# Mixer two's output projection in two phases, the layer norm of its convolution two steps later

## The chip, the cores and the metric

The kernel runs on one core of a Trainium2 chip. The time is device microseconds (us) from the start to the end of one execution, and the median over several executions is what counts. PE is the matrix engine (TensorE), DVE the vector engine, ACT the scalar engine, SP the engine that issues the weight transfers, POOL the general engine, which does nothing in this part. PSUM has eight banks of 128 x 512 float32 values, called `ps[0]` to `ps[7]`; PE writes its sums there.

## The reference, cut to what matters

The program is two transformer blocks on 256 tokens of width 1024. The change lies in mixer two, the first sublayer of the second block:

```python
def head_group_mixer(h, positions, w_in, conv_w, conv_b, conv_ln_w, conv_ln_b, ret_gn_w, w_out):
    proj = h @ w_in
    ca, cb, rq, rk, rv, rg = jnp.split(proj, cuts, axis=-1)
    y_conv = conv_module(ca, cb, conv_w, conv_b, conv_ln_w, conv_ln_b)
    y = retention(rq, rk, rv, positions)
    ...                                   # group norm of y over each head
    y_ret = jax.nn.silu(rg) * y.reshape(B, S, RET_HEADS * RET_DV)
    merged = jnp.concatenate([y_conv, y_ret], axis=-1).astype(h.dtype)
    return merged @ w_out

def conv_module(a, b, conv_w, conv_b, ln_w, ln_b):
    u = a * jax.nn.sigmoid(b)
    y = lax.conv_general_dilated(...) + conv_b      # 31 taps, one filter per channel, 512 channels
    mu = jnp.mean(yf, axis=-1, keepdims=True)
    var = jnp.mean(jnp.square(yf - mu), axis=-1, keepdims=True)
    yn = (yf - mu) * lax.rsqrt(var + EPS) * ln_w + ln_b
    return jax.nn.silu(yn)
```

After it come `h + ...`, an RMS norm, and a cross-attention whose query projection is `xq_w` and whose keys are `mem_n @ xkv_w[:, :1024]`. Everything is float32.

## The kernel before

**Tiles and precision.** Activations lie transposed: a tile is 128 channels by 256 tokens. A weight matrix is cut into strips of 128 output channels; a strip is eight 128 x 128 tiles, one for each 128 input channels, and is one transfer of 512 KB into one of four slots of `raw` (the ring). To keep float32 accuracy with fast matmuls, each strip is split: ACT rounds it into `whi` (`split_hi`, L368) and DVE subtracts to get `wlo` (`split_lo`, L379). Activations are split in the same way. A product is then whi times high, whi times low, wlo times high. Two forms exist in `strip`: three matmuls of 256 columns each (L401, L402, L403), or, where high and low lie side by side, one of 512 columns and one of 256 (L405, L406); the second form leaves its sum in two halves of a bank, which the reader adds. Splits run three strips ahead of the matmuls (`LEAD`).

**Order of work.** Every engine runs its own list of instructions in the order in which the program wrote it; semaphores tie them. `PHASES` lists the strips: `mixb` (20 strips, mixer two's input projection), `memk` (8 strips, the keys of the cross-attention), `wo2` (8 strips, mixer two's output projection), `xq` (8 strips, the queries), and others. `mixb` and `memk` are one loop of 28 steps q = 0 to 27 on each of PE (`pe_mixb`), ACT (`act_mixb`) and DVE (`dve_mixb`). At step q PE multiplies strip q and then does small matmuls of the retention and of the norms; DVE reads the finished strip from its bank (L1560, L1548, L1569), does the vector work of the retention, splits strip q+3 and then does some taps of the convolution. The `memk` strips (q = 20 to 27) aren't split; they are multiplied as plain float32 (L1288).

**The convolution** has 4 channel tiles and 31 taps: 124 DVE instructions that add a shifted and scaled tile into `cy` (4 of L1490, 120 of L1494). `taps_before(q)` deals them out: 5 in each of the steps 4 to 19 and 11 in each of the steps 20 to 23. `LN0 = 24` is the step before which all are done.

**The layer norm over `cy`** follows in the steps 25 to 27: PE sums the channels after strip 25 (L1329, waits for all taps), DVE subtracts the mean (L1533), ACT squares (L1441), PE sums the squares after strip 26 (L416 on `csq`), ACT takes the root (L1444), DVE inverts it (L1522), PE spreads it over the partitions after strip 27 (L423 on `col_inv`), DVE scales (L1537), ACT applies silu (L1451) and rounds (L1455), DVE makes the low part (L1541). The result is the tiles 4 to 7 of `oz2`; the retention's output is its tiles 0 to 3 (`z_lo`, L1606). The semaphores are `conv_step`, `ln_mu`, `ln_cen`, `ln_sq`, `ln_var`, `ln_sd`, `ln_r`, `ln_bc`, `ln_n`, `c_hi` and `c_lo`.

**The output projection** `wo2` has one strip per output tile, in the 512 plus 256 form, ring of four banks. `late=4` in `pe_residual` makes its first two strips start with the retention's four input tiles each and take the convolution's four tiles afterwards; the other six take all eight in turn. DVE adds each output tile to the residual `res` in two instructions (L712, L715), ACT makes the high part of `x` (L470) and a square for the next norm (L475), DVE the low part (L490) and the sum of squares (L485). `xq` starts right behind and needs the eight tiles of `x` one after the other; after its first strip PE sums the squares (L416 on `sqsum`).

Of the kernel before, what the change touches and what calls it, by code (L numbers as in the profile page):

```python
# [26 lines left out]
ALU = mybir.AluOpType  # L27
ACT = mybir.ActivationFunctionType
# [36 lines left out]
    ("mixb", 20, KT, 20, 3), ("memk", KT, KT, KT, 3), ("wo2", KT, KT, KT, 4),  # L65
# [31 lines left out]
def build(nc, io):  # L97
# [12 lines left out]
    with ctx:  # L110
# [528 lines left out]
        halves = {"wo": 0, "f2out": KT, "wo2": 2 * KT, "xo": 3 * KT, "down": 4 * KT}  # L639
# [633 lines left out]
        def pe_mixb(pe):  # L1273
            for q in range(STEPS):
# [49 lines left out]
                if q == LN0 + 1:  # L1324

                    pe.wait_ge(conv_step, 4 * TAPS)
                    pe.wait_ge(ra_dec, HEADS)
                    for t in range(4):
                        mm = nc.tensor.matmul(ps[4][:, 0:NX], ones[:, :], cy[:, t, :], start=t == 0, stop=t == 3)  # L1329
                    mm.then_inc(ln_mu, 1)  # L1330
                if q == LN0 + 2:
                    for t in range(4):
                        pe.wait_ge(ln_sq, t + 1)
                        mm = token_sums(ps[5], csq[:, t, :], blocks(NX), one_col, t == 0, t == 3)
                    mm.then_inc(ln_var, 1)
                if q == LN0 + 3:
                    pe.wait_ge(ln_r, 1)
                    spread(ps[5][:, P:], col_inv[:, 2, :], blocks(NX)).then_inc(ln_bc, 1)
# [60 lines left out]
        def act_mixb(act):  # L1399
            for q in range(STEPS):  # L1400
# [37 lines left out]
                if q == LN0 + 2:  # L1438
                    for t in range(4):
                        act.wait_ge(ln_cen, t + 1)  # L1440
                        nc.scalar.activation(csq[:, t, :], cy[:, t, :], ACT.Square).then_inc(ln_sq, 1)  # L1441
                if q == LN0 + 3:
                    act.wait_ge(ln_var, 1)
                    nc.scalar.activation(col_root[:, 2, 0:2], ps[5][:, 0:2], ACT.Sqrt, bias=epsc[:, 0:1],  # L1444
                                         scale=1.0 / CONV).then_inc(ln_sd, 1)
            act_conv_out(act)
# [49 lines left out]
        def dve_mixb(dve):  # L1496
            for q in range(STEPS):
# [689 lines left out]
```

## Time and profile before

| what | value |
|---|---|
| median of 3 runs | 1011.83 us (1011.17 to 1014.35) |
| the profiled execution's own time | 1014.66 us |
| its span, first to last instruction | 1012.8 us |
| PE busy | 988.3 us (98%) |
| DVE busy | 698.1 us (69%) |
| ACT busy | 507.3 us (50%) |
| chain that ended last, by engine | PE 78%, DVE 13%, ACT 3%, issue 3%, DMA 3% |
| chain, by line | L401, L402, L403 18% each; L405 12%; L406 6%; DVE cy L1494 3%; DVE wlo L379 3% |
| DMA | 172.82 MB, mean 171 GB/s |

A share of the span is an average over many stages. The mixer's 28 steps, its output projection and the first strip of the queries lie between 595 and 737 us, and the rows further down are from there. Where a row ends with a bracket, it is the time that the engine sat idle before the instruction and what released it. An instruction's start is more certain than its end for PE, whose matmuls overlap.

### The profile page before, as it was taken

What the parts mean: (1) busy time and instruction counts of PE and PEld (TensorE: products, weight loads), DVE (VectorE), ACT (ScalarE), POOL (GpSimd) and SP (SyncE); (2) the same over time, 40 slices, a digit from 0 to 9 for tenths busy, and PEclk for the clock granted to TensorE, in tenths of its full rate; (3) what the DMA queues carried; (4) which work ended last, traced back from release to release, by engine and by line L of the source; (5) the groups of instructions that cost most, each with busy time, mean ns of one, the idle gap of its engine ahead of it and who ended that gap; (6) DMA issues with size and microseconds to landing.
All of it is one profiled execution on the core that took longest, in us unless ns stands there. A gap on an engine that the chain in (4) does not pass through costs nothing.

```text
span 1012.8 us, 19909 instructions
## 1 busy us (share of the span) xinstructions
PE 988.3 (98%) x7365; PEld 930.8 (92%) x7365; DVE 698.1 (69%) x1267; ACT 507.3 (50%) x820; POOL 37.0 (4%) x53
## 2 busy tenths in 40 slices
PE   9999999999999999999999999899999999999996
PEld 8999999998988898999998899787899899998885
DVE  6766665554687779666675659987865588885553
ACT  6544444464466556654554466332664465544441
POOL 4500000020010000000000000000000000000000
PEclk9999999999999999999999999999999999999998
DMA  7655575447643345555566564313654356555561
GB/s 255 197 176 179 173 229 171 144 128 250 223 140 126 106 144 187 188 186 186 183 220 191 174 237 159 125 64 104 209 166 129 109 180 204 185 190 190 181 190 45
DMA packets 46028, 172.82 MB, mean 171 GB/s; under 512 B 5434, under 2 KB 6226, under 8 KB 45456
## 3 DMA queue, kind: packets, MB, share of 16 engines
q1 hardware_dynamic: 44352, 163.20, 49.5%
q0 software_dynamic: 1472, 8.76, 2.7%
q8 instruction: 40, 0.66, 0.3%
q14 instruction: 20, 0.16, 0.0%
q10 hardware_dynamic: 144, 0.03, 0.0%
HBM read 170.90 MB, written 3.77 MB: 172 GB/s over the span
## 4 chain that ended last, share of the span: by engine, by line
PE 78%; DVE 13%; ACT 3%; issue 3%; DMA 3%; SPq 0%; DVEq 0%; ACTq 0%
PE bank L401 18%; PE bank L402 18%; PE bank L403 18%; PE bank L405 12%; PE bank L406 6%; DVE cy L1494 3%; DVE wlo L379 3%; DMA raw<-in_w_mix 2%; ACT whi L368 1%; PE bank L1288 1%; DVE x L490 1%; DVE res L715 1%; PE bank L1680 1%; PE bank L1657 1%; PE bank L894 1%
## 5 line engine op out<-in xcount | busy, mean ns | idle before, releaser
L401 PE MATMUL bank<-x,whi 128*128 128x256 f32 (+1 forms) x1464 | 419.4, 286 | 2.6 <-DVE x L490 1.7
L402 PE MATMUL bank<-x,whi 128*128 128x256 f32 (+1 forms) x1464 | 414.8, 283 | 0.0
L403 PE MATMUL bank<-x,wlo 128*128 128x256 f32 (+1 forms) x1464 | 413.7, 283 | 0.0
L379 DVE TENSOR_TENSOR wlo<-raw,whi 128x1024 fp32r<-128x1024 f32 (+1 forms) x285 | 359.8, 1266 | 21.4 <-ACT whi L368 21.4
L368 ACT ACTIVATE whi<-raw 128x1024 fp32r<-128x1024 f32 (+1 forms) x285 | 309.1, 1087 | 112.9 <-PE bank L403 62.1
L401 PEld LDWEIGHTS bank<-x,whi 128*128 128x128 f32 x1464 | 275.9, 188 | 11.2 <-issue 4.8
L403 PEld LDWEIGHTS bank<-x,wlo 128*128 128x128 f32 x1464 | 276.3, 189 | 0.0
L402 PEld LDWEIGHTS bank<-x,whi 128*128 128x128 f32 x1464 | 275.8, 188 | 0.2
L405 PE MATMUL bank<-hid,whi 128*128 128x512 f32 x432 | 152.7, 396 | 0.0
L406 PE MATMUL bank<-hid,wlo 128*128 128x256 f32 x432 | 121.8, 282 | 0.0
L405 PEld LDWEIGHTS bank<-hid,whi 128*128 128x128 f32 x432 | 81.2, 188 | 19.5
L406 PEld LDWEIGHTS bank<-hid,wlo 128*128 128x128 f32 x432 | 81.1, 188 | 0.0
L470 ACT ACTIVATE x<-res,gains 128x256 fp32r<-128x256 f32 (+2 forms) x48 | 24.4, 514 | 83.2 <-DVE res L715 54.3
L599 ACT ACTIVATE hid<-hd 128x272 f32 (+3 forms) x44 | 18.7, 425 | 86.6 <-DVE hd L629 86.6
L712 DVE SCALAR_TENSOR_TENSOR res<-bank,res 128x256 f32<-128x256 f32 (+1 forms) x40 | 16.8, 421 | 60.0 <-PE bank L406 60.0
L401 PE MATMUL bank<-hid,whi 128*128 128x272 f32 x176 | 50.7, 288 | 0.0
L403 PE MATMUL bank<-hid,wlo 128*128 128x272 f32 x176 | 50.5, 287 | 0.0
L402 PE MATMUL bank<-hid,whi 128*128 128x272 f32 x176 | 50.5, 287 | 0.0
L1494 DVE SCALAR_TENSOR_TENSOR cy<-glu,convw,cy 128x256 f32<-128x256 f32 x120 | 49.3, 479 | 0.0
L405 PE MATMUL bank<-oz,whi 128*128 128x512 f32 x128 | 45.7, 399 | 0.8 <-DVE oz L1541 0.8
L626 DVE TENSOR_TENSOR tu<-bank,rstd 128x272 f32<-128x272 f32 (+1 forms) x44 | 19.0, 432 | 36.9 <-PE bank L403 36.9
L622 DVE TENSOR_TENSOR tg<-bank,rstd 128x272 f32<-128x272 f32 (+1 forms) x44 | 19.0, 432 | 32.1 <-PE bank L403 29.9
(277 smaller groups left out, 1191.5 us busy)
## 6 DMA issues: line engine op xcount, KB each, us to landing
raw<-in_w_f2in SPq DMA_DIRECT2D x44, 512.0 KB, 3.5
raw<-in_w_f1in SPq DMA_DIRECT2D x42, 512.0 KB, 3.5
raw<-in_w_mix SPq DMA_DIRECT2D x35, 512.0 KB, 3.9
raw<-in_w_up SPq DMA_DIRECT2D x32, 512.0 KB, 3.5
raw<-in_w_down SPq DMA_DIRECT2D x32, 512.0 KB, 4.0
raw<-in_w_f1out SPq DMA_DIRECT2D x16, 704.0 KB, 4.2
raw<-in_w_f2out SPq DMA_DIRECT2D x16, 704.0 KB, 4.2
raw<-in_w_mixb SPq DMA_DIRECT2D x20, 512.0 KB, 3.5
```

The lines of the kernel that those rows point to most:

```text
L368: nc.scalar.activation(whi[:, s, 0:tiles * P], raw[:, s, 0:tiles * P], ACT.Copy).then_inc(w_hi, 1)
L379: nc.vector.tensor_tensor(wlo[:, s, 0:tiles * P], raw[:, s, 0:tiles * P], whi[:, s, 0:tiles * P], ALU.subtract).then_inc(w_lo, 1)
L401: nc.tensor.matmul(out, whi[:, s, w], hi, start=first, stop=False)
L402: nc.tensor.matmul(out, whi[:, s, w], lo, start=False, stop=False)
L403: mm = nc.tensor.matmul(out, wlo[:, s, w], hi, start=False, stop=last)
L405: nc.tensor.matmul(out, whi[:, s, w], both, start=first, stop=False)
L406: mm = nc.tensor.matmul(out[:, 0:NX], wlo[:, s, w], hi, start=False, stop=last)
L470: nc.scalar.activation(x_tile(0, m, full), res_tile(m, full), ACT.Copy, scale=gain(n, m)).then_inc(x_hi, 1)
L599: nc.scalar.activation(hid(0, u, width), hd[:, 0:width], ACT.Copy).then_inc(f["hhi"], 1)
L622: nc.vector.tensor_tensor(tg[:, 0:width], out, rstd[:, 0:width], ALU.mult).then_inc(acc_free, 1)
L626: nc.vector.tensor_tensor(tu[:, 0:width], out, rstd[:, 0:width], ALU.mult).then_inc(acc_free, 1)
L1494: nc.vector.scalar_tensor_tensor(cy[:, t, :], src, w, cy[:, t, :], ALU.mult, ALU.add).then_inc(conv_step, 1)
```

## The change

Four things change together.

1. **The projection runs in two phases.** The weights of `wo2` are packed anew: strip j of 0 to 3 holds, for the two output tiles 2j and 2j+1, the four weight tiles of the retention; strip j of 4 to 7 holds, for the output tiles 2(j-4) and 2(j-4)+1, those of the convolution. A bank now holds two output tiles side by side, and four banks hold all eight. PE runs strips 0 to 3 for all banks (first phase, waits only for `z_lo`), and then 4 to 7 (second phase, waits for `c_lo`). Each tile takes three matmuls of 256 columns (L1638, L1639, L1640 in the new file).
2. **The residual takes two tiles at once**: one DVE instruction on 128 x 512 (L1662) in place of four on 128 x 256, and only after strips 4 to 7.
3. **The layer norm moves by two steps**: `LN0` is 26. The sum comes after strip 27, the sum of squares after the projection's strip 0, the spread after its strip 1, and DVE's scaling, ACT's silu and the low parts lie beside strips 2 and 3.
4. **The taps are dealt out anew**: 4 in each of the steps 4 to 19 and 10 in each of the steps 20 to 25.

The pieces of `pe_mixb`, `act_mixb` and `dve_mixb` for the layer norm become functions of a step (`pe_layer_norm` and so on) and are otherwise as they were.

```diff
-    ("mixb", 20, KT, 20, 3), ("memk", KT, KT, KT, 3), ("wo2", KT, KT, KT, 4),
+    ("mixb", 20, KT, 20, 3), ("memk", KT, KT, KT, 3), ("wo2", KT, KT, HALF, 4),
...
-        TAPS_EARLY, TAPS_LATE = 5, 11
+        TAPS_EARLY, TAPS_LATE = 4, 10
         RET0 = 13
         MEM0 = 4
-        LN0 = 24
+        LN0 = 26
...
+        def pe_layer_norm(pe, step):
+            if step == 1:
+
+                pe.wait_ge(conv_step, 4 * TAPS)
+                pe.wait_ge(ra_dec, HEADS)
+                for t in range(4):
+                    mm = nc.tensor.matmul(ps[4][:, 0:NX], ones[:, :], cy[:, t, :], start=t == 0, stop=t == 3)
+                mm.then_inc(ln_mu, 1)
+            if step == 2:
+                for t in range(4):
+                    pe.wait_ge(ln_sq, t + 1)
+                    mm = token_sums(ps[5], csq[:, t, :], blocks(NX), one_col, t == 0, t == 3)
+                mm.then_inc(ln_var, 1)
+            if step == 3:
+                pe.wait_ge(ln_r, 1)
+                spread(ps[5][:, P:], col_inv[:, 2, :], blocks(NX)).then_inc(ln_bc, 1)
...
+        def pe_wo2(pe):
+            for j in range(KT):
+                second, u = j // HALF, j % HALF
+                s = (oc + j) % RING
+                pe.wait_ge(w_lo, splits(oc + j))
+                out = ps[banks[ogrp + u]] if second else start_group(pe, ogrp, 1, u, 0)
+                for half in range(2):
+                    own = out[:, half * NX:(half + 1) * NX]
+                    for t in range(HALF):
+                        k = HALF * second + t
+                        if u == 0 and half == 0:
+                            pe.wait_ge(c_lo if second else z_lo, t + 1)
+                        w = slice((HALF * half + t) * P, (HALF * half + t + 1) * P)
+                        opens = not second and half == 0 and t == 0
+                        nc.tensor.matmul(own, whi[:, s, w], oz2[:, k, 0, :], start=opens, stop=False)
+                        nc.tensor.matmul(own, whi[:, s, w], oz2[:, k, 1, :], start=False, stop=False)
+                        mm = nc.tensor.matmul(own, wlo[:, s, w], oz2[:, k, 0, :], start=False,
+                                              stop=second == 1 and half == 1 and t == HALF - 1)
+                mm.then_inc(pe_done, 1)
+                pe_layer_norm(pe, STEPS + j - LN0)
+
+        def act_wo2(act):
+            for j in range(KT):
+                split_hi(act, oc, 1, j, LEAD)
+                act_layer_norm(act, STEPS + j - LN0)
+                if j >= HALF:
+                    act.wait_ge(acc_free, ogrp + j - HALF + 1)
+                    for half in range(2):
+                        act_prep(act, N_XATT, 2 * (j - HALF) + half, False, True, par=half)
+
+        def dve_wo2(dve):
+            def pair(t):
+                return res[:, t:t + 2, :].rearrange("p m (s t) -> p m s t", s=2)[:, :, :, 0:P]
+
+            for j in range(KT):
+                u = j - HALF
+                if u >= 0:
+                    dve.wait_ge(pe_done, oc + j + 1)
+                    nc.vector.tensor_tensor(pair(2 * u), ps[banks[ogrp + u]][:, :].rearrange(
+                        "p (m s t) -> p m s t", m=2, s=2), pair(2 * u), ALU.add).then_inc(acc_free, 1)
+                dve_layer_norm(dve, STEPS + j - LN0)
+                if u < HALF - 1:
+                    split_lo(dve, oc, 1, j, LEAD)
+                if u >= 0:
+                    for half in range(2):
+                        dve_prep(dve, N_XATT, 2 * u + half, False)
+                        dve_square(dve, N_XATT, 2 * u + half, False, half)
+                if u == HALF - 1:
+                    split_lo(dve, oc, 1, j, LEAD)
...
-    arrays["w_wo2"] = strips(np.roll(a["w_out_2"], CONV, axis=0))
+    w = strips(np.roll(a["w_out_2"], CONV, axis=0)).reshape(HALF, 2, P, 2, HALF * P)
+    arrays["w_wo2"] = w.transpose(3, 0, 2, 1, 4).reshape(KT, P, KT * P)
```

How the instructions stand now, at the three places that matter. On DVE, the last `memk` steps before: `km` is the read of a strip at the start of a step, `cy<-glu` are taps, `wlo` is a split, and `cy<-bank` is the subtraction of the mean.

```order
L1569 TENSOR_TENSOR km<-bank,memr 128x256 [waits pe_done]
L1592 RECIPROCAL col_inv<-col_root 128x4 [waits gn_bc,gn_sd]
L1606 TENSOR_TENSOR oz_107<-zt,oz_107 128x256 [waits z_hi]
L1569 TENSOR_TENSOR km<-bank,memr 128x256 [waits pe_done]
L1596 SCALAR_TENSOR_TENSOR yr<-yr,vecs,bank 128x256 [waits gn_bc]
L1602 TENSOR_TENSOR zt<-yr,rg 128x256 [waits z_lo,rg_done,gn_n]
L379 TENSOR_TENSOR wlo<-raw,whi 128x1024 [waits w_hi]
L1533 SCALAR_TENSOR_TENSOR cy<-bank,cy 128x256 [waits ln_mu]
```

The same steps, 24 and 25, after the change, up to the subtraction of the mean:

```order
L1580 TENSOR_TENSOR km<-bank,memr 128x256 [waits pe_done]
L1603 RECIPROCAL col_inv<-col_root 128x4 [waits gn_bc,gn_sd]
L1617 TENSOR_TENSOR oz_107<-zt,oz_107 128x256 [waits z_hi]
L1500 SCALAR_TENSOR_TENSOR cy<-glu,convw,cy 128x256 [waits conv_step] x10
L1580 TENSOR_TENSOR km<-bank,memr 128x256 [waits pe_done]
L1607 SCALAR_TENSOR_TENSOR yr<-yr,vecs,bank 128x256 [waits gn_bc]
L1613 TENSOR_TENSOR zt<-yr,rg 128x256 [waits z_lo,rg_done,gn_n]
L379 TENSOR_TENSOR wlo<-raw,whi 128x1024 [waits w_hi]
L1500 SCALAR_TENSOR_TENSOR cy<-glu,convw,cy 128x256 [waits conv_step] x10
L1580 TENSOR_TENSOR km<-bank,memr 128x256 [waits pe_done]
L1617 TENSOR_TENSOR oz_107<-zt,oz_107 128x256 [waits z_hi]
L379 TENSOR_TENSOR wlo<-raw,whi 128x1024 [waits w_hi]
```

Two blocks of ten taps now stand in steps 24 and 25, the second behind a split. On PE, the layer norm before and the start of the projection:

```order
L1329 MATMUL bank<-cy,ones 128x256 x3
L1288 MATMUL bank<-mem,raw 128x256 [waits acc_free,w_in1]
L1288 MATMUL bank<-mem,raw 128x256 x7
L416 MATMUL bank<-ones,csq 128x1 [waits ln_sq]
...
L1288 MATMUL bank<-mem,raw 128x256 [waits acc_free,w_in2]
L1288 MATMUL bank<-mem,raw 128x256 x7
L423 MATMUL bank<-ident,col_inv 128x128 [waits ln_r]
L423 MATMUL bank<-ident,col_inv 128x128
L405 MATMUL bank<-oz_107,whi 128x512 [waits z_lo,acc_free,w_lo]
L406 MATMUL bank<-oz_107,wlo 128x256
```

And after, from the end of strip 27 on:

```order
L1288 MATMUL bank<-mem,raw 128x256 x7
L1332 MATMUL bank<-cy,ones 128x256 [waits ra_dec,conv_step]
L1332 MATMUL bank<-cy,ones 128x256 x3
L1638 MATMUL bank<-oz_107,whi 128x256 [waits z_lo,acc_free,w_lo]
...
L416 MATMUL bank<-ones,csq 128x1 [waits ln_sq]
...
L423 MATMUL bank<-ident,col_inv 128x128 [waits ln_r]
L423 MATMUL bank<-ident,col_inv 128x128
L1638 MATMUL bank<-oz_107,whi 128x256 [waits acc_free,w_lo]
```

All `memk` strips now stand before the sum, and a whole strip of the projection between each of the norm's pieces. On DVE, one output tile of the projection before (`res<-bank` is the residual's sum, `x` the low part, `sqsum` the sum of squares):

```order
L712 SCALAR_TENSOR_TENSOR res<-bank,res 128x2x128 [waits pe_done]
L715 SCALAR_TENSOR_TENSOR res<-bank,res 128x2x128 [waits res_half]
L379 TENSOR_TENSOR wlo<-raw,whi 128x1024 [waits w_hi]
L490 SCALAR_TENSOR_TENSOR x_52<-res,gains,x_52 128x256 [waits x_hi]
L485 TENSOR_TENSOR sqsum<-sqsum,sq 128x256 [waits sq_added,sq_ready]
```

And the last two strips of the projection after:

```order
L1662 TENSOR_TENSOR res<-bank,res 128x4x128 [waits pe_done]
L379 TENSOR_TENSOR wlo<-raw,whi 128x1024 [waits w_hi]
L490 SCALAR_TENSOR_TENSOR x_52<-res,gains,x_52 128x256 [waits x_hi]
L485 TENSOR_TENSOR sqsum<-sqsum,sq 128x256 [waits sq_added,sq_ready]
L490 SCALAR_TENSOR_TENSOR x_52<-res,gains,x_52 128x256 [waits x_hi]
L485 TENSOR_TENSOR sqsum<-sqsum,sq 128x256 [waits sq_added,sq_ready]
L1662 TENSOR_TENSOR res<-bank,res 128x4x128 [waits pe_done]
L490 SCALAR_TENSOR_TENSOR x_52<-res,gains,x_52 128x256 [waits x_hi]
L485 TENSOR_TENSOR sqsum<-sqsum,sq 128x256 [waits sq_added,sq_ready]
L490 SCALAR_TENSOR_TENSOR x_52<-res,gains,x_52 128x256 [waits x_hi]
L485 TENSOR_TENSOR sqsum<-sqsum,sq 128x256 [waits sq_added,sq_ready]
```

Each of the last four strips brings work for two tiles; the tiles 6 and 7 of `x` both come behind the last strip.

## Rows read from the trace of the kernel before

**Rows 1.** Stretches: length, PE, PEld, DVE, ACT, POOL busy (x instructions), PEclk, DMA, GB/s.

```profile
615.00:655.00 40.00, 35.98 (x292) 33.72 (x291) 39.76 (x86) 17.78 (x28) 0.00 (x0) 1.00 0.40 131
695.00:705.00 10.00, 8.32 (x40) 7.03 (x40) 6.29 (x17) 3.83 (x7) 0.00 (x0) 0.83 0.18 52
```

**Rows 2.** PE's waits, 590 to 760 us: us in total, times, longest.

```profile
PE bank L1319 <- DVE tu L1560: 1.3, 1, 1.3
PE bank L1319 <- ACT v L1431: 0.8, 1, 0.8
...
PE bank L1310 <- DVE qr L1548: 0.4, 1, 0.4
```

**Rows 3.** PE by time, steps 10 and 12: start, us, instruction, idle before.

```profile
626.78 0.50 PE L416 MATMUL bank<-ones,msq 128*128 128x1 f32 x4
627.14 0.68 PE L1310 MATMUL bank<-qr,swap 128*128 128x256 f32 x2
...
634.40 0.50 PE L416 MATMUL bank<-ones,msq 128*128 128x1 f32 x4
635.64 0.67 PE L1310 MATMUL bank<-qr,swap 128*128 128x256 f32 x2 [0.74 <-DVE hd L1514]
```

**Rows 4.** DVE by time, end of step 12 and start of step 13.

```profile
640.45 1.22 DVE L379 TENSOR_TENSOR wlo<-raw,whi 128x1024 fp32r<-128x1024 f32 x1
641.58 2.06 DVE L1494 SCALAR_TENSOR_TENSOR cy<-glu,convw,cy 128x256 f32<-128x256 f32 x5
643.56 0.42 DVE L1560 TENSOR_TENSOR tu<-bank,rstd 128x256 f32<-128x256 f32 x1
```

**Rows 5.** DVE by time, steps 20 to 25.

```profile
672.68 0.42 DVE L1569 TENSOR_TENSOR km<-bank,memr 128x256 f32<-128x256 f32 x1 [1.17 <-PE bank L1288]
...
696.12 0.42 DVE L1569 TENSOR_TENSOR km<-bank,memr 128x256 f32<-128x256 f32 x1
...
698.25 1.22 DVE L379 TENSOR_TENSOR wlo<-raw,whi 128x1024 fp32r<-128x1024 f32 x1
```

**Rows 6.** PE by time, from strip 24 to the first strip of the queries.

```profile
687.78 7.15 PE L1288 MATMUL bank<-mem,raw 128*128 128x256 f32 x32
696.68 0.66 PE L1379 MATMUL bank<-ident,col_inv 128*64 128x128 f32 x8 [1.75 <-DVE col_inv L1592]
697.27 3.40 PE L1329 MATMUL bank<-cy,ones 128*128 128x256 f32 x8
700.46 3.94 PE L1288 MATMUL bank<-mem,raw 128*128 128x256 f32 x16
704.24 1.84 PE L416 MATMUL bank<-ones,csq 128*128 128x1 f32 x16
...
710.24 0.43 PE L423 MATMUL bank<-ident,col_inv 128*128 128x128 f32 x2 [0.59 <-DVE col_inv L1522]
710.42 0.48 PE L405 MATMUL bank<-oz,whi 128*128 128x512 f32 x1
...
714.25 0.51 PE L405 MATMUL bank<-oz,whi 128*128 128x512 f32 x1 [0.77 <-DVE oz L1541]
...
734.14 0.28 PE L401 MATMUL bank<-x,whi 128*128 128x256 f32 x1
...
736.96 0.50 PE L416 MATMUL bank<-ones,sqsum 128*128 128x1 f32 x4
```

**Rows 7.** ACT by time, the squares of the layer norm.

```profile
701.16 1.41 ACT L1441 ACTIVATE csq<-cy 128x256 f32<-128x256 f32 x4 [1.41 <-DVE cy L1533]
```

**Rows 8.** DVE by time, the work behind a tile of the projection.

```profile
728.19 0.48 DVE L490 SCALAR_TENSOR_TENSOR x<-res,gains,x 128x256 fp32r<-128x256 f32 x1
728.59 0.42 DVE L485 TENSOR_TENSOR sqsum<-sqsum,sq 128x256 f32<-128x256 f32 x1
```

**Rows 9.** A 128 x 512 read of a bank: ns least, median, most; first and last start.

```profile
L1768 DVE TENSOR_TENSOR oz<-bank,oz x4: 684/688/692, 783.4 to 799.7; 128x512 fp32r<-128x512 f32 x4
```

**Rows 10.** Weight loads by form, 595 to 745 us: count, busy us, mean ns.

```profile
L401 PEld LDWEIGHTS bank<-x,whi 128*128 128x128 f32 x177 | 33.3, 188 | 0.5 <-issue 0.2
```

More of the change, by code:

```diff
@@ L1323, in pe_mixb @@
                     pe_retention(pe, q - RET0)
[L1324 to L1338, printed above, removed]
+                pe_layer_norm(pe, q - LN0)
+        def pe_layer_norm(pe, step):
[13 more added lines that the diff above has]
+                spread(ps[5][:, P:], col_inv[:, 2, :], blocks(NX)).then_inc(ln_bc, 1)
         def pe_retention(pe, r):
@@ L1437, in act_mixb, with act_layer_norm @@
                     act_retention(act, q - RET0)
[L1438 to L1446, printed above, removed]
+                act_layer_norm(act, q - LN0)
+        def act_layer_norm(act, step):
+            if step == 2:
+                for t in range(4):
+                    act.wait_ge(ln_cen, t + 1)
+                    nc.scalar.activation(csq[:, t, :], cy[:, t, :], ACT.Square).then_inc(ln_sq, 1)
+            if step == 3:
+                act.wait_ge(ln_var, 1)
+                nc.scalar.activation(col_root[:, 2, 0:2], ps[5][:, 0:2], ACT.Sqrt, bias=epsc[:, 0:1],
+                                     scale=1.0 / CONV).then_inc(ln_sd, 1)
+                act_conv_out(act)
         def act_conv_out(act):
@@ L1519, in dve_mixb @@
                     nc.vector.reciprocal(col_inv[:, 0, 0:2], col_root[:, 0, 0:2]).then_inc(m_inv, 1)
-                if q == LN0 + 3:
-                    dve.wait_ge(ln_sd, 1)
-                    nc.vector.reciprocal(col_inv[:, 2, 0:2], col_root[:, 2, 0:2]).then_inc(ln_r, 1)
                 if q >= RET0:
@@ L1606, in dve_retention @@
                 nc.vector.tensor_tensor(oz2[:, t, 1, :], zt[:, t % 2, :], oz2[:, t, 0, :], ALU.subtract).then_inc(z_lo, 1)
+        oc, ogrp = first["wo2"]
+        def pe_wo2(pe):
[18 more added lines that the diff above has]
+                pe_layer_norm(pe, STEPS + j - LN0)
@@ L1990, in _ @@
             act_mixb(act)
-            act_residual(act, "wo2", N_XATT, False, 1)
+            act_wo2(act)
             act_xattn(act)
@@ L2061, in _ @@
             pe_mixb(pe)
-            pe_residual(pe, "wo2", 1, NX, pair_rhs(oz2),
-                        lambda k: pe.wait_ge(z_lo, k + 1) if k < 4 else pe.wait_ge(c_lo, k - 3), late=4)
+            pe_wo2(pe)
             pe_xattn(pe)
```

35 lines of the change are left out of this document (21 added, 14 removed).

## The prediction, made before the changed kernel ran

> **What bounds the kernel now.** I read the page first: PE is busy for 98% of the span, and the chain that ended last is PE for 78% and DVE for 13%, with the convolution's taps as the largest DVE line. So time is to be had only where PE stands still, or runs at the lower clock. Then the stretches, to see where DVE is full: from 615 to 655 us DVE is busy for 39.76 of 40 us and PE idle for 4.0 [rows 1]. Then PE's waits: in the steps 9 to 15 there are five that DVE ends, the longest 1.3, 0.7 and 0.4 us, and one of 0.8 us that ACT ends [rows 2, 3]; the five are 4.0 - 0.8 = 3.2 us together. Last, PE by time around the layer norm: 1.75 us of waiting before 696.68, 0.59 before 710.24, 0.77 before 714.25 [rows 6]. That makes 6.3 us of idle PE that DVE causes. The granted clock is 0.83 on average from 695 to 705 us [rows 1]; as it has two levels, 1.2 and 2.4 GHz, that is 3.4 us at 1.2 GHz and costs 1.7 us. It came after the wait of 1.75 us. The waits of 0.4 to 1.3 us from 615 to 655 us lie in a stretch with a granted clock of 1.00 [rows 1, 2].
>
> **The early steps: fewer taps.** A tap costs (643.56 - 641.58) / 5 = 0.396 us of DVE's time [rows 4]. Each of the steps 4 to 19 loses one, 6.3 us in all. DVE is full there, so what it reads for PE comes earlier by 0.4 us more with each step: 2.4 us by step 10, 4.0 us by step 14. PE gets back its waits there, and no more. How much is a wait? In step 12 the matmul L1310 starts 1.24 us after the sums before it, in the unstalled step 10 it is 0.36 us [rows 3]; the wait cost 0.88 us, the idle time says 0.74. With 0.14 us more for each, the five waits are 3.2 + 0.7 = 3.9 us. The wait for ACT stays: PE spreads, ACT copies twice, PE goes on, and nothing of it depends on taps. Bounds: 3.2 (idle alone) to 4.1 us. I take 3.9. From step 16 to strip 20 PE was never idle, so it simply runs 3.9 us earlier.
>
> **The late steps: more taps.** Now the end of the last tap. DVE begins step 20 when PE hands over strip 20 (it had been idle for 1.17 us), at 672.68 - 3.9 = 668.8 us. From there to the end of the 44 late taps took 696.12 - 672.68 = 23.4 us [rows 5]. Now there are 60 late taps: 16 x 0.396 = 6.3 us more. And DVE's other work of the steps 24 and 25, which stood behind the last tap, now stands in front of it: from 696.12 to the end of the split begun at 698.25, 1.1 us long, is 3.3 us, of which 0.2 was a wait that falls away: 3.1 us [rows 4, 5]. Sum: 668.8 + 23.4 + 6.3 + 3.1 = 701.6 us.
>
> PE meanwhile: strips 24 and 25 ended at 687.78 + 7.15 = 694.93, now 691.0. The reciprocal that it waited for (1.75 us) is ready at 691.1, since DVE's step 24 begins at 696.12 - 3.9 - 4 x 0.396 = 690.6 [rows 5]. Then 0.6 us for L1379 and the strips 26 and 27 at 7.15 / 2 = 3.6 us each: 698.8 us [rows 6]. There PE stands until the last tap, 2.9 us, and nothing else is queued that could run: the projection's first phase, ready to go, stands behind the sum on PE's in-order list. This is the new wait.
>
> **From the sum to the queries.** The sum took 700.46 - 697.27 = 3.2 us, at the low clock. The 64 tiles of the projection take 0.355 us each, as the 56 tiles from 714.25 to 734.14 did (19.9 us): 22.7 us. The sums of squares take 1.7 us (1.84 less the overlap with what follows), the spread 710.42 - 710.24 = 0.2 [rows 6]. The three-matmul form: a query strip, 24 matmuls of 256 columns from 734.14 to 736.96, is 0.353 us for each tile [rows 6], so I book no difference.
>
> What hides in these strips: the subtraction and the squares ended at 701.16 + 1.41 = 702.6, 2.1 us after the sum [rows 6, 7], and strip 0 is 2.8 us long. Root and reciprocal are one small instruction each behind the sums of squares, and PE asks for them a strip later. From the spread to the first low part it was 714.25 - 710.24 = 4.0 us; PE asks for it 5.9 us after the spread, behind strips 2 and 3. So the waits of 0.59 and 0.77 us fall away with about 2 us to spare each. Behind ACT's wait for the sums of squares are queued the high parts of strips 5 to 7, needed only 9 us later, and SP's loads of strips 4 to 7 wait for the splits of strips 0 to 3, some 10 us ahead of need.
>
> **The handover to the queries.** This is a loss. A tile of DVE's work behind a strip was 0.8 (two reads) + 1.1 (split) + 0.4 + 0.3 [rows 4, 8]. Now a strip brings two tiles: one read on 128 x 512, which the trace doesn't show on `res`; its nearest row is 0.69 us, 0.6 with overlap [rows 9], and at most the two old reads, 0.8. I take 0.6. The step is 0.6 + 1.1 + 2 x (0.4 + 0.3) = 3.2 us against 2.8 us of PE; over strips 5 and 6 DVE falls 0.75 us behind. Then come, all behind the last strip, the read (0.7), ACT's high part (0.5) and DVE's low part (0.5) of tile 6, while PE has six tiles of the first query strip to do, 2.1 us: it waits 0.5 us, and for tile 7, whose high part stands behind a square on ACT, another 0.4. I take 0.9 us; bounds 0 and 2.0.
>
> **The sum.** From the last tap: 0.1 (semaphore) + 3.2 + 22.7 + 1.7 + 0.2 + 0.9 + 2.8, and 0.2 for the rest of the low clock in the work behind, is 31.8 us. First query strip done at 701.6 + 31.8 = 733.4, against 736.96: 3.5 us earlier. Nothing behind it changes, and it is bound by PE as before. Checked the other way: 3.9 + 1.75 + 0.59 + 0.77 gained, 2.9 + 0.9 lost, is 3.2.
>
> The clock: I have booked the same low stretch as before, since the wait is longer (2.9 against 1.75 us). It may be absent, 1.7 us better, or reach on for as long again, 1.7 us worse. The Trainium skill (TensorE: Matmul & The Clock Gate, Part 1) says that the gate is half open by default and that only TensorE's activity keeps it open; by that rule one wait of 2.9 us is worse than five small ones, and the trace agrees, with its only low stretch in the mixer behind the longest wait.
>
> The profiled execution took 1014.66 us, 1.9 more than its span; the median of the runs is 2.8 us lower. Some of these runs may not have had the low stretch that the profile shows, while a 2.9 us wait is surer to bring one. For that I take 0.3 us off: 3.2 us in place of 3.5. On the profiled time that is 1011.5, on the median 1011.83 - 3.2 = 1008.6 us.
>
> **Rivals.**
> *The clock stays up, or DVE catches up sooner* (chance 0.13). The wait falls so that no low stretch follows it, as none followed the 1.3 us wait. Then 3.2 + 1.7 = 4.9 us: 1006.9. Against it: 1.75 us sufficed before.
> *The handover and the norm cost more* (0.17). If DVE meets each PE strip late, if ACT's squares stand before the high parts, and if the low clock lasts, then up to 1.1 + 1.7 us go: 1009.8 to 1011.4, say 1010.5. For it: DVE has 3.2 us of work per 2.8 us strip, a margin below zero.
> *The taps are only put off* (0.05). If the early waits hang on something else than the taps (ACT, or the rotation's own chain on DVE), PE stays where it was at step 20, and the last tap ends at 705.5: the sum gives 737.3, 0.4 us slower: 1012.2. It decides as soon as less than 0.4 us comes back early. Against it: rows 2 and 3 name DVE, and DVE is full.
> *The narrower matmuls show their weight loads* (0.03), in the 64 tiles of the projection: three loads per tile in place of two, each 0.188 us [rows 10]. Were the third one bare, 64 x 0.188 = 12.0 us: 1020.6, clearly slower. It decides from 3.2 / 64 = 0.05 us per tile on. Against it: the query strip does just this at 0.353 us per tile [rows 6], with loads of the same length under it.
>
> The Trainium skill (TensorE: Matmul & The Clock Gate, Back-to-back issue gap) gives sustained spacings of 81 ns for 128 columns and 131 ns for 512, spacing set by load and matmul together. An estimate from that page, with some 97 ns for 256 columns, makes the old pair 0.23 us and the new triple 0.29, 4 us slower over 64 tiles, which would eat the whole gain. The trace has 0.355 and 0.353, and I go by it.
>
> **Chances and range.** Forecast 0.60, with its own range of 1007.4 to 1009.8; the rivals 0.13, 0.17, 0.05, 0.03; others 0.02. What a measurement of this kernel can tell from no change is 0.3%, 3.0 us, so the forecast lies at the border: half of it (0.35) and the first rival (0.13) and a little of the rest are faster, 0.50 in all; slower are the weight loads, the others and a small part of the put-off taps, 0.06; within it 0.44. The range that holds 8 in 10: 1006.4 to 1011.3.
>
> **What would show it.** Right: PE's five waits on DVE in steps 9 to 15 gone and only ACT's 0.8 left; L1332 starting 2.5 to 3.3 us after the end of strip 27, its releaser a tap, at about 701.6 us; no wait at `ln_sq`, `ln_r`, `c_lo`; two waits of some 0.4 us at tiles 6 and 7 of the first query strip; triples at 0.353 us. Wrong: waits left in the early steps, a wait before L1332 under 1 or over 4 us, a second low stretch, or triples over 0.36 us.

## The result, and the profile after

The changed kernel took 1010.87 us (median of 22 runs, 1008.07 to 1014.69), the kernel before 1013.44 us in 22 runs beside it (1011.01 to 1016.79): a ratio of 0.9981, 95% interval 0.9972 to 0.9990. In a second comparison, with 12 and 23 runs, it was 0.9990 (0.9975 to 1.0004), an interval that includes no change. It is a little faster: the ratio of the first comparison means 1.9 us (interval 1.0 to 2.8), the means there are 2.1 us apart and the medians 2.6, where 3.2 were forecast.

The profiled execution of the changed kernel took 1014.69 us with a span of 1012.8, by chance the same as the one of before (1014.66 and 1012.8). From its page: busy times, then the chain's shares.

```profile
span 1012.8 us, 20024 instructions
PE 988.7 (98%) x7429; PEld 935.0 (92%) x7429; DVE 694.1 (69%) x1255; ACT 507.8 (50%) x820; POOL 36.5 (4%) x53
PE 81%; DVE 10%; DMA 3%; issue 3%; ACT 2%; SPq 0%; DVEq 0%; ACTq 0%
```

Equal spans don't mean that nothing happened. Executions also vary ahead of the change: the mixer's first PE instruction starts at 594.63 us in the one of before and at 597.85 in the other, and between 593.28 and 597.85 in the twelve profiles of this case. A stretch of low clock there explains 1.7 us of that at most, and the rest stays open. The stretch from there to the end of the first query strip is what the change touches: 594.63 to 736.96, 142.33 us, before [rows 6], and 597.85 to 736.91, 139.06 us, after. That is 3.27 us less. From that point on to the last residual both take 265.90 us: nothing is given back later.

PE's waits of the changed kernel, 590 to 760 us (total, times, longest). Where five waits for DVE stood [rows 2], with three more around the norm [rows 6], there are these:

```profile
PE bank L1332 <- DVE cy L1500: 2.8, 1, 2.8
PE bank L1319 <- ACT v L1434: 0.8, 1, 0.8
PE bank L401 <- DVE x L490: 0.5, 1, 0.5
PE bank L1382 <- DVE col_inv L1603: 0.2, 1, 0.2
```

Its stretches, columns as in rows 1: the early steps, ten microseconds around the new wait, and within them the part at the low clock.

```profile
615.00:655.00 40.00, 39.15 (x322) 37.19 (x321) 39.76 (x84) 18.85 (x31) 0.00 (x0) 1.00 0.43 151
700.00:710.00 10.00, 7.21 (x33) 6.17 (x32) 10.00 (x21) 3.71 (x7) 0.00 (x0) 0.83 0.60 216
705.98:709.40 3.42, 3.42 (x15) 3.07 (x14) 3.42 (x8) 1.68 (x4) 0.00 (x0) 0.50 0.52 169
```

DVE is as full as before in the early steps (39.76 us), but PE's idle time there is 0.85 us where it was 4.0 [rows 1]. PE by time, from strips 26 and 27 to the queries (start, us, instruction, idle before):

```profile
694.92 7.17 PE L1288 MATMUL bank<-mem,raw 128*128 128x256 f32 x32
704.88 2.77 PE L1332 MATMUL bank<-cy,ones 128*128 128x256 f32 x8 [2.79 <-DVE cy L1500]
707.09 0.78 PE L1638 MATMUL bank<-oz,whi 128*128 128x256 f32 x1
708.09 0.41 PE L1638 MATMUL bank<-oz,whi 128*128 128x256 f32 x1
...
711.14 1.84 PE L416 MATMUL bank<-ones,csq 128*128 128x1 f32 x16
712.84 0.36 PE L1638 MATMUL bank<-oz,whi 128*128 128x256 f32 x1
...
715.75 0.38 PE L423 MATMUL bank<-ident,col_inv 128*128 128x128 f32 x2
...
717.04 0.28 PE L1638 MATMUL bank<-oz,whi 128*128 128x256 f32 x1
717.40 0.28 PE L1638 MATMUL bank<-oz,whi 128*128 128x256 f32 x1
...
732.95 0.29 PE L401 MATMUL bank<-x,whi 128*128 128x256 f32 x1
...
735.72 0.39 PE L401 MATMUL bank<-x,whi 128*128 128x256 f32 x1 [0.48 <-DVE x L490]
...
736.45 0.38 PE L401 MATMUL bank<-x,whi 128*128 128x256 f32 x1
...
736.91 0.50 PE L416 MATMUL bank<-ones,sqsum 128*128 128x1 f32 x4
```

The new wait is there, 2.79 us long, and it ends with the last tap. One tile of the projection is 717.40 - 717.04, 0.353 us on average. The low clock (705.98 to 709.40) covers the second half of the sum and more than half of the first strip: 707.09 - 704.88 = 2.2 us for the sum, 711.14 - 707.09 = 4.05 us for a strip that takes 712.84 to 715.75, 2.9 us, at the full clock.

### The profile page after: what moved, and what is told of

Same layout as the page of the kernel before. It is cut to its first block, busy times and chain, and to the rows that moved or that the text cites. A ratio compares the mean times of both kernels' runs of the same rounds, so it can differ in the third digit from the quotient of the medians.

```text
span 1012.8 us, 20024 instructions
## 1 busy us (share of the span) xinstructions
PE 988.7 (98%) x7429; PEld 935.0 (92%) x7429; DVE 694.1 (69%) x1255; ACT 507.8 (50%) x820; POOL 36.5 (4%) x53
## 4 chain that ended last, share of the span: by engine, by line
PE 81%; DVE 10%; DMA 3%; issue 3%; ACT 2%; SPq 0%; DVEq 0%; ACTq 0%
PE bank L401 19%; PE bank L402 19%; PE bank L403 19%; PE bank L405 10%; PE bank L406 5%; DVE cy L1500 2%; DMA raw<-in_w_mix 2%; DVE wlo L379 2%; DVE x L490 1%; ACT whi L368 1%; PE bank L416 1%; DVE res L715 1%; PE bank L1743 1%; PE bank L1720 1%; DVE sqsum L485 1%
## 5 line engine op out<-in xcount | busy, mean ns | idle before, releaser
L712 DVE SCALAR_TENSOR_TENSOR res<-bank,res 128x256 f32<-128x256 f32 (+1 forms) x32 | 13.5, 421 | 59.0 <-PE bank L406 59.0
L596 ACT ACTIVATE sg<-tg 128x272 f32<-128x272 f32 (+1 forms) x44 | 18.7, 425 | 33.3 <-DVE tg L622 33.2
```

The costliest lines, as they stand in the source:

```text
L596: nc.scalar.activation(sg[:, 0:width], tg[:, 0:width], ACT.Silu).then_inc(f["silu"], 1)
```

## Why a profile and a median disagreed

The prediction took 3.5 us off the stretch, and 3.27 came off. But the medians fell by less, and from a higher start. A second profile of the changed kernel (r_after), with 12 timed runs, looks at how much two executions differ.

> The changed kernel again, beside the kernel before on one chip, to split the difference by the clock that each run lists (span times twice the missing share of the clock is the time at 1.2 GHz; the span less half of it is what it would take at 2.4 GHz). Theory A (the work is 3.2 to 3.5 us shorter, as in the profiles, and the clock takes part of it back): without the clock's share 3.4 us less than before, time at 1.2 GHz some 1 to 2 us more than before, in all 0.998. Theory B (part of the gain is lost to something later in the program in the timed runs): the time at 1.2 GHz is the same in both, and the rest differs by 2 us only.

It measured 1011.75 us, ratio 0.9990 (0.9975 to 1.0004). In its profile the same wait stands, and nothing behind it is slow. PE by time, then two stretches:

```profile
702.44 1.99 PE L1332 MATMUL bank<-cy,ones 128*128 128x256 f32 x8 [2.79 <-DVE cy L1500]
704.09 0.47 PE L1638 MATMUL bank<-oz,whi 128*128 128x256 f32 x1
```

```profile
700.00:710.00 10.00, 7.56 (x58) 7.35 (x59) 8.84 (x19) 5.10 (x9) 0.00 (x0) 1.00 0.68 227
240.00:244.00 4.00, 3.55 (x17) 3.58 (x18) 3.08 (x5) 2.41 (x6) 0.51 (x1) 0.57 0.09 24
```

The sum takes 704.09 - 702.44 = 1.65 us here and 2.2 there. The stretch of the change is 137.49 us, 1.6 less than in the first profile. So behind the same wait of 2.79 us there is a stretch of 3.4 us at 1.2 GHz in one execution and none in another. The same goes for a place at 240 or 262 us, far ahead of the change: six of the twelve profiles of this case have such a stretch there, these three among them.

This asks for statistics, and each timed run has them: it lists its span and its mean granted clock. With two levels, the time at 1.2 GHz is 2 x (1 - clock) x span, and clock x span is what the run would take at 2.4 GHz throughout, if PE were the limit all the time; below it is called the work. The clock is listed to three decimals, so one run's time at 1.2 GHz is known in steps of 2 us. And not all of that time costs something: each profile ends with 4.9 to 8.2 us at 1.2 GHz in which PE has next to nothing left to do. In the kernel before:

```profile
1004.90:1012.80 7.90, 1.35 (x6) 0.86 (x5) 2.71 (x6) 0.26 (x1) 0.00 (x0) 0.50 0.38 133
```

Both kernels end alike, so this adds scatter to the differences and should cancel in their means. These are the means of the difference to the kernel before on the same chip, with two standard errors (for the changed kernel its 34 runs of both comparisons against 46 runs of the kernel before on two chips, since the 22 of the first comparison have no clock listed; their mean differs by 2.1 us as well):

| kernel | median, us | ratio (95%) | mean difference, us | of it work | time at 1.2 GHz |
|---|---|---|---|---|---|
| changed, both comparisons | 1010.87, 1011.75 | 0.9981, 0.9990 | -2.1 ± 0.7 | -3.3 ± 0.6 | +1.9 ± 1.3 |
| e1 old taps | 1017.66 | 1.0030 (1.0013 to 1.0048) | +3.3 ± 1.4 | +1.1 ± 0.9 | +3.9 ± 2.6 |
| e2 fill the wait | 1010.97 | 0.9971 (0.9957 to 0.9986) | -3.0 ± 1.1 | -2.1 ± 1.2 | -1.9 ± 2.7 |
| e4 taps alone | 1016.58 | 1.0036 (1.0022 to 1.0050) | +3.8 ± 1.2 | +0.8 ± 1.1 | +5.9 ± 2.3 |
| e5 before, filled | 1014.62 | 0.9996 (0.9984 to 1.0009) | -0.1 ± 1.0 | +0.4 ± 0.9 | -1.0 ± 2.6 |
| e6 taps in the gaps | 1009.68 | 0.9951 (0.9932 to 0.9970) | -4.5 ± 1.1 | -5.5 ± 1.0 | +1.7 ± 2.0 |
| e7 and squares first | 1007.11 | 0.9942 (0.9920 to 0.9964) | -5.6 ± 1.5 | -5.4 ± 1.2 | -0.8 ± 2.1 |
| e8 and wide sums | 1005.67 | 0.9930 (0.9910 to 0.9950) | -7.1 ± 0.9 | -6.5 ± 1.0 | -1.1 ± 2.7 |
| e9 old taps, squares first | 1012.98 | 0.9990 (0.9978 to 1.0001) | -1.2 ± 1.1 | -0.7 ± 1.0 | -1.4 ± 1.8 |
| e10 wide sums alone | 1010.93 | 0.9969 (0.9954 to 0.9984) | -2.9 ± 1.4 | -2.7 ± 1.1 | -0.3 ± 2.5 |

The first line holds the likely answer. The work is 3.3 us shorter, which the two profiles show as well (the stretch at 2.4 GHz is 140.65 us in e5 below, with the kernel before's own order, and 137.49 in r_after: 3.2 less). The changed kernel spends 1.9 us more at 1.2 GHz, half of which, 1.0 us, is lost if PE is the limit there. The error of that share is 0.6 us, and it comes from a comparison across chips: the kernel before itself has means of 9.2, 9.8 and 11.5 us at 1.2 GHz on three chips. On one chip alone (the 12 runs beside r_after) it is 3.1 ± 2.0 us. So a larger share of low clock is likely and not shown.

And the start was off. The three runs shown had a median of 1011.83; the 22 have 1013.44, and three more sets on three chips 1014.16, 1013.37 and 1013.88. The three runs are the first three of those 22, and their median was 1.6 us below that of all.

## Experiments

**e2 and e5: does the wait cost more than its length?** In e2 PE does twelve matmuls of 128 columns whose result nobody uses in the wait of 2.8 us; in e5 the kernel before does seven in its wait of 1.75 us.

```diff
             if step == 1:
-
+                for _ in range(12):
+                    nc.tensor.matmul(ps[6][:, 0:P], ones[:, :], ones[:, :], start=True, stop=True)
                 pe.wait_ge(conv_step, 4 * TAPS)
```

> The changed kernel with 12 extra matmuls of 128 columns (some 2.5 us, their result unused) on PE ahead of its 2.8 us wait for the last tap. Theory A, that the wait draws a stretch of 3.4 to 3.6 us at 1.2 GHz in nearly every run and this is what eats part of the gain: no low stretch between 700 and 712 us, L1332 at full speed, 1.6 us faster than the changed kernel, some 4.2 us (0.41%) faster than before in the timed runs. Theory B, that the clock is not what the timed runs lose: the profile may be faster, the timed runs are like the changed kernel's, 0.9981 of before.

> The kernel before with 7 extra matmuls of 128 columns (some 1.5 us, result unused) on PE ahead of its 1.75 us wait after strip 25. Theory A says that the shorter wait of the kernel before draws a low stretch in only some of its runs: then filling it gains less than filling the wait of the changed kernel does, 0.3 to 1.0 us in the mean. If it is drawn in every run: 1.6 us faster than before (0.16%). Theory B (the clock plays no part in timed runs): no change, within 0.2 us.

PE by time in e2: no idle time is left before the sum, and it runs at the full clock (704.19 - 702.54 = 1.65 us).

```profile
699.59 2.84 PE L1329 MATMUL bank<-ones 128*128 128x128 f32 x24
702.54 1.99 PE L1333 MATMUL bank<-cy,ones 128*128 128x256 f32 x8
704.19 0.47 PE L1639 MATMUL bank<-oz,whi 128*128 128x256 f32 x1
```

Its stretch is 137.49 us, just that of r_after: the filling neither costs nor gains work. Its time at 1.2 GHz is less than the kernel before's in the mean (-1.9 ± 2.7), where the changed kernel's is more (+1.9 ± 1.3). It fits a wait that pulls down the clock in some of the runs, but 0.9 us between e2 and the changed kernel is no more than the errors, and e2's gain of 3.0 us falls short of the 4.2 expected. e5 gains nothing in the timed runs (-0.1 ± 1.0), where 1.7 us would have gone if each run of the kernel before had the low stretch that its profile shows behind the wait of 1.75 us. So not every run has it. Two profiles further down say the same: in e1 and e9 that wait is back, and the clock behind it stays at 1.00. PE's wait, then the stretch, first in e1 and then in e9:

```profile
696.55 0.66 PE L1382 MATMUL bank<-ident,col_inv 128*64 128x128 f32 x8 [1.75 <-DVE col_inv L1603]
695.00:712.00 17.00, 14.30 (x89) 12.89 (x90) 10.28 (x20) 6.54 (x11) 0.00 (x0) 1.00 0.55 188
...
695.51 0.66 PE L1382 MATMUL bank<-ident,col_inv 128*64 128x128 f32 x8 [1.76 <-DVE col_inv L1603]
695.00:712.00 17.00, 16.49 (x110) 15.28 (x111) 10.53 (x20) 7.38 (x11) 0.00 (x0) 1.00 0.55 192
```

The low stretch follows the wait of 1.75 us in one of three profiles, and the wait of 2.79 us in two of three (the first profile and e10 below, and not r_after). That the longer wait meets one more often fits these numbers, but they are too few to show it. The prediction had booked the stretch for both kernels, with 0.3 us for the difference.

**e1, e4, e9: the parts alone.** e1 is the changed kernel with the old dealing of the taps (5 and 11), e4 the kernel before with `TAPS_EARLY, TAPS_LATE = 4, 15`.

> The changed kernel with the old dealing of the taps: 5 in each of the steps 4 to 19, 11 in each of the steps 20 to 23 (LN0 stays 26, so the steps 24 and 25 have none). My theory: the early waits of 3.9 us come back, as does the 1.75 us wait for the group norm's reciprocal after strip 25; no wait stands before the layer norm's sum, since the last tap is done two steps ahead; only the waits of 0.59 and 0.77 us are gone and the handover costs 0.5. So 0.9 us less than the kernel before, 2.4 us more than the changed kernel as the profiles have it. Rival, that the two-phase projection and the later norm bring the gain and the taps are incidental: about as fast as the changed kernel, and PE's waits in the steps 9 to 15 absent also here.

> The kernel before with the taps alone changed: 4 in each of the steps 4 to 19 and 15 in each of the steps 20 to 23, layer norm and projection as before. My theory: PE comes to strip 25 3.9 us earlier, and then waits for DVE, whose last tap ends at 672.7 - 3.9 + 23.4 + 6.3 = 698.5 us in place of 696.1: 2.4 us slower than before, PE's wait before L1379 8 us long in place of 1.75, with a longer low stretch, so up to 4 us slower. Rival, that fewer early taps are worth 3.9 us by themselves: some 2 to 4 us faster than before.

e4 shows why the taps need the later norm. PE's waits are below; what the early steps gain is waited off around the end of the taps, 2.07 and 3.89 us before two groups of transposes where one wait of 8 us had been expected:

```profile
PE bank L1379 <- DVE col_inv L1592: 6.0, 2, 3.9
PE bank L1319 <- ACT v L1431: 0.8, 1, 0.8
```

Its profile has a low stretch of 3.4 us behind the first of them and one of 6.8 us that begins in the second:

```profile
680.00:690.00 10.00, 7.93 (x37) 6.31 (x36) 10.00 (x27) 0.68 (x2) 0.00 (x0) 0.83 0.18 63
690.00:705.00 15.00, 11.11 (x46) 8.95 (x45) 11.74 (x30) 4.36 (x8) 0.00 (x0) 0.77 0.20 70
```

The timed runs have 5.9 us more at 1.2 GHz: of the loss of 3.8 us about 3.0 (5.9 / 2) is clock and 0.8 ± 1.1 is work. This is the clearest case of waits that cost clock. e1 went against its expectation, +3.3 us where a small gain had been forecast. The cause, which e9 then tests, stands in ACT's rows, then PE's:

```profile
708.60 1.06 ACT L368 ACTIVATE whi<-raw 128x1024 fp32r<-128x1024 f32 x1 [3.25 <-DMA raw<-in_w_wo]
709.56 1.32 ACT L1447 ACTIVATE csq<-cy 128x256 f32<-128x256 f32 x4
```

```profile
710.01 1.95 PE L416 MATMUL bank<-ones,csq 128*128 128x1 f32 x16 [1.15 <-ACT csq L1447]
```

In `act_wo2` the split of the projection's strip 3 stands ahead of the squares. Where the sum comes earlier than in the changed kernel, the weights of that strip haven't landed: ACT waits 3.25 us for a transfer, with squares behind it whose input DVE begins to deliver at 706.52, PE waits 1.15 us, and behind the sums of squares the clock is low from 712.9 to 716.3. e9 is e1 with the squares ahead of that split:

```diff
             for j in range(KT):
+                if j == 0:
+                    act_layer_norm(act, STEPS + j - LN0)
                 split_hi(act, oc, 1, j, LEAD)
-                act_layer_norm(act, STEPS + j - LN0)
+                if j:
+                    act_layer_norm(act, STEPS + j - LN0)
```

> The changed kernel with the old dealing of the taps (5 and 11), as in e1, and with ACT's squares of the layer norm ahead of the split of the projection's strip 3, as in e7. Theory: e1 was 3.3 us slower than the kernel before because the squares stood behind a split whose weights landed late (1.2 us of waiting before the sums of squares, and a low stretch behind it) and because the waits for taps were back. With the squares ahead, the 1.2 us and the low stretch behind the sums of squares go: some 1.5 to 3 us less than e1, about level with the kernel before (-0.5 to +1.5 us), and its stretch from the mixer's start to the end of the first query strip comes from 142.9 to about 141 us. Rival: the early waits alone cost it; then it stays within 1 us of e1, at +2.5 or more.

It came out at -1.2 ± 1.1 us, 4.5 ± 1.8 less than e1, where 1.5 to 3 were expected; its stretch is 140.0 us against 142.9, and that 2.9 is the wait of 1.15 and the low clock of 1.7. The rest of the 4.5 is within the error. The rival, that the early waits alone cost e1 its time, falls. The five early waits for DVE are all in e9's profile. So in timed runs the projection in two phases and the later norm bring about 1 us without the new dealing, and the new dealing about another; each has an error as large as itself. The profiles at the full clock split the work more sharply: 140.65 us (e5, the old order), 140.00 (e9), 137.49 (r_after). The projection and the norm are worth 0.65 us of it, the new dealing 2.5.

**e6 to e8: is the wait needed?** DVE isn't full everywhere. In the changed kernel it sits idle for 1.50, 0.38, 0.82 and 1.71 us before the instructions at 662.28, 666.59, 667.84 and 671.93, in the steps 17 to 19, while taps remain. e6 deals the taps into these gaps:

```diff
-            n = (min(q, 20) - TAP0) * TAPS_EARLY + max(q - 20, 0) * TAPS_LATE
-            return min(n, 4 * TAPS)
+            return sum((4, 4, 4, 4, 4, 4, 4, 4, 4, 4, 4, 4, 4, 7, 5, 8, 9, 9, 9, 9, 8, 8)[:max(q - TAP0, 0)])
```

> The changed kernel with the taps dealt by where DVE stands idle in its profile: 4 in each of the steps 4 to 16, then 7, 5 and 8 in the steps 17, 18, 19 (DVE idle 1.5, 0.4 and 1.7 us there), and 9, 9, 9, 9, 8, 8 in the steps 20 to 25. Eight taps leave the late steps: the last one ends 8 x 0.396 = 3.2 us earlier, against a wait of 2.8 us. My theory (the wait before the sum is the price of late DVE work, and the low clock comes with it): the wait is gone, no low stretch, 2.8 + 1.6 = 4.4 us faster than the changed kernel, some 6.5 us (0.6%) faster than before. Rival, that PE is slowed by these taps in the steps 17 to 20 as it was in the early ones: waits of 0.3 to 1 us come up there and half of the gain goes.

The wait for taps is gone, the stretch 136.69 us, and the mean 4.5 ± 1.1 us below the kernel before; 6.5 had been expected. But the order on ACT from e1 shows again. ACT, PE, and the stretch behind, all of e6:

```profile
703.15 1.06 ACT L368 ACTIVATE whi<-raw 128x1024 fp32r<-128x1024 f32 x1 [2.81 <-DMA raw<-in_w_wo]
704.12 1.32 ACT L1446 ACTIVATE csq<-cy 128x256 f32<-128x256 f32 x4
```

```profile
704.57 1.95 PE L416 MATMUL bank<-ones,csq 128*128 128x1 f32 x16 [0.58 <-ACT csq L1446]
706.38 0.36 PE L1637 MATMUL bank<-oz,whi 128*128 128x256 f32 x1
```

```profile
707.30:710.70 3.40, 3.40 (x19) 3.40 (x18) 0.92 (x1) 0.90 (x1) 0.00 (x0) 0.51 0.71 239
```

e7 puts the squares first, as e9 does. e8 also lets PE multiply `csq` by `ones` the other way round, 256 columns wide, so that the sums stand in every partition and need no spread:

```diff
-                    mm = token_sums(ps[5], csq[:, t, :], blocks(NX), one_col, t == 0, t == 3)
+                    mm = nc.tensor.matmul(ps[5][:, P:P + NX], ones[:, :], csq[:, t, :], start=t == 0, stop=t == 3)
```

> The kernel with the taps in DVE's gaps, and on ACT the four squares of the layer norm ahead of the split of the projection's strip 3, whose transfer comes late (in that kernel's profile ACT began the split at 703.15, released by the DMA, and PE waited 0.6 us for the squares). My theory: PE's wait for the squares goes, and the low stretch behind it, which was drawn by the wait together with the sums of squares (16 matmuls of one column): 0.6 to 2.2 us faster than that kernel, 0.993 to 0.9945 of before. Rival: the split becomes late instead and PE waits 0.5 us for it at strip 3, nothing is won.

> As the one before, and the sums of squares taken as four matmuls with the squares as the moving operand (256 columns, the sum already spread over the partitions), with root and reciprocal on 128 x 256; the spread L423 is gone. Theory: if one-column matmuls count as idle for the clock, the low stretch between 700 and 712 us goes in all runs; PE's own work is the same within 0.2 us (1.8 for 1.7 + 0.2), DVE and ACT have 0.3 us each more in places where PE doesn't wait. Time at 1.2 GHz 3 us less, 1.5 us faster than the one before. Rival: no low stretch is left there anyway, or it stays: same time within 0.3 us.

e7: stretch 134.24 us, -5.6 ± 1.5: the wait for the squares is gone and so is the low stretch, 2.45 us less than e6. e8: 133.93 us, -7.1 ± 0.9, median 1005.67 in 6 runs. It is faster than both kernels, by about 5 us than the changed one. The 1.5 us that e8 was expected to gain on e7 stand in the means, but not the 3 us less at 1.2 GHz that should have brought them (-1.1 ± 2.7 against -0.8 ± 2.1). PE's waits in e8, and its clock from the mixer to near the end, in one stretch:

```profile
PE bank L1318 <- ACT v L1430: 0.8, 1, 0.8
PE bank L401 <- DVE x L490: 0.5, 1, 0.5
```

```profile
590.00:997.00 407.00, 401.64 (x2906) 374.59 (x2904) 299.65 (x551) 200.06 (x316) 1.23 (x3) 1.00 0.46 160
```

**e10: wide sums alone**, in the changed kernel, to see whether they matter by themselves.

> The changed kernel, with the layer norm's sum of squares done as four matmuls of 256 columns over ones (the sum stands in every partition, so the spread goes and root and reciprocal work on 128 x 256). Its taps stay as in the change, so the wait of 2.8 us for the last tap stays. Theory 1 (a low stretch is drawn by waits of PE and by one-column matmuls alike): the wait of 2.8 us stays, the sums of squares cost 0.5 instead of 1.7 us: 1.2 to 1.5 us less than the changed kernel (ratio to before about 0.997), with less time at the low clock by up to 1 us. Theory 2 (the pieces of the norm are hidden or moved by it, since root and reciprocal of 256 columns come later than the second strip's end): a new wait before strip 2 or the second phase, and no gain over the changed kernel.

```profile
703.23 2.59 PE L1332 MATMUL bank<-cy,ones 128*128 128x256 f32 x8 [2.79 <-DVE cy L1497]
...
709.47 1.89 PE L1337 MATMUL bank<-csq,ones 128*128 128x256 f32 x8
711.01 0.47 PE L1635 MATMUL bank<-oz,whi 128*128 128x256 f32 x1
```

PE in e9, the sum over `cy`, which has the same form:

```profile
703.11 1.89 PE L1332 MATMUL bank<-cy,ones 128*128 128x256 f32 x8
704.65 0.47 PE L1638 MATMUL bank<-oz,whi 128*128 128x256 f32 x1
```

My price was wrong: the wide sums take 711.01 - 709.47 = 1.54 us, not 0.5, as the sum in e9 does (704.65 - 703.11), and save 0.16 on the 1.7 of the narrow ones, and the spread. Its work is 2.7 ± 1.1 us below the kernel before and the mean 2.9 ± 1.4, which is the changed kernel within the errors; its profile has a low stretch behind the wait, of 3.4 us between 704.3 and 707.9, and a stretch of 138.78 us against 139.06 in the first profile of the changed kernel, which had one too. What the last step of e8 brought over e7, 1.5 us in the mean and 0.3 in the stretch, is no more than its error. The new waits of theory 2 didn't come.

## The prediction, point by point

- **Early waits, 3.9 us.** Right. The transposes of step 16 come 59.40 us behind the mixer's start before and 55.43 after, 3.97 us earlier; ACT's 0.8 stayed.
- **The last tap.** Forecast for 701.6 - 594.63 = 106.97 us behind the mixer's start; it ended at 704.83, 106.98 behind it. The wait was 2.79 against 2.9.
- **Sum, low clock and strip 0.** 3.2 + 2.8 + 0.2 for the rest of the low clock were booked; it was 2.2 + 4.05, the same 6.2 us. The low stretch only lay later, over strip 0.
- **Projection at 0.355 us per tile.** 0.353. The third weight load is hidden, so the rival of bare loads falls, and so does the estimate from the spacings of the Trainium skill (TensorE: Matmul & The Clock Gate, Back-to-back issue gap): no 4 us were lost.
- **Norm's waits gone.** They are gone, on a margin for which the prediction gave the wrong reason. It took the time of the squares from the kernel before and looked at root, reciprocal and spread, and not at the split that stands ahead of the squares on ACT. In the changed kernel that split began at 705.67, while PE was still at the sum, and the squares at 708.46 lost nothing to it. With the sum earlier (e1, e6) it costs 0.6 to 1.15 us.
- **The handover, 0.9 us.** Slightly low. The first query strip took 736.91 - 732.95 = 3.96 us against 2.83: 1.1 us lost, over tiles 6 and 7. The list of waits shows 0.5; the rest is in the pitch, 736.45 - 735.72 = 0.73 us where a tile takes 0.35. (The prediction's own step, 0.6 + 1.1 + 2 x (0.4 + 0.3), adds up to 3.1 us and not to 3.2.)
- **The step to the median failed, in two terms.** The first is the base: 1011.83 us was taken as the kernel before's time, while 22 runs have 1013.44. That moves the forecast by 1.6 us, and no reading of a trace would have told it; the spread of the three (1011.17 to 1014.35) could have, and with the profiled execution's 1014.66 the median of four was 1013.1. Of the 2.3 us between the forecast of 1008.6 and the measured 1010.87 it is the larger part; the rest is the gain, 2.6 between the medians in place of 3.2. The second is the size of the gain, and in it the clock, where 0.3 us were taken off. The runs show 1.9 ± 1.3 us more at 1.2 GHz, 1.0 us of time. I had booked the low stretch alike for both kernels, since the one profile had it; the profiles have it behind neither wait each time. With 1.0 in place of 0.3 the sum is 3.5 - 1.0 = 2.5, against the measured 1.9 and 2.1 ± 0.7. That the longer wait is what adds this time is the likeliest reading and not shown, as e2, which fills the wait, differs from the changed kernel by no more than the errors.
- **The rivals.** The clock staying up occurs, in r_after's profile, but not as the rule, and not by the way forecast, as the wait is as long there. The measured median lies within the times given for the dearer handover and norm, 1009.8 to 1011.4, but that is luck: the handover lost 1.1 us, the norm nothing, and the low stretch did not grow; the base put it there. The taps weren't only put off. The Trainium skill's rule (TensorE: Matmul & The Clock Gate, Part 1), by which activity of TensorE holds the clock, fits e4, whose waits of 2.07 and 3.89 us come with 3.4 and 6.8 us at 1.2 GHz; the profile of r_after has the wait of 2.79 us and a clock of 1.00 behind it, so here it tells a tendency and not one execution.

What stays open: why one execution draws a low stretch behind a given wait and the next does not, and how much of e2's better clock is real.

## What to carry to other kernels

Split each run's time into work (span x clock) and time at the low clock before you compare, and take a base of more than three runs when the effect is a few us of a thousand: the profiles and the timed runs agree on the work (3.2 and 3.3 ± 0.6 us), while the median of three was off by 1.6. Before a large wait is accepted in exchange for small ones, look for idle time of the engine that is late (DVE's 4.4 us in the steps 17 to 19), and deal its work there; together with the squares put first that was worth as much again as the change itself (137.49 to 134.24 us, after 140.65 to 137.49). In an in-order list, look at what stands ahead of the instruction that others wait for, also where its own wait is on a transfer: its margin is gone as soon as something before it gets faster.

## What the runs showed of the hardware

- The granted clock falls to 1.2 GHz for some 3.4 us, in e4 once for 6.8, and not in each execution: behind the same 2.79 us wait it fell in the first profile and in e10 and not in r_after; behind the wait of 1.75 us it fell in the kernel before and not in e1 and e9.
- It does not need a long wait just ahead. In e1 and e6 it fell after waits of 1.15 and 0.58 us that were followed by 16 matmuls of one column, 1.8 us in which PE counts as busy. In the eight other profiles with these one-column matmuls, e7 among them, no wait stood before them and no low stretch behind them. That is ten profiles and no proof of a cause.
- Sums over channels as four float32 matmuls of 256 columns cost 1.54 us, nearly as much as 16 of one column, 1.7 us.
